# Sixteen modulation pieces moved from ahead of the RWKV products into the steps of the recurrence's chunk chain

## The chip, the cores and the metric

The kernel runs on one core of one Trainium2 chip. The metric is the device time of one execution in microseconds (us), as the median of several runs. Engines: PE (TensorE, with its weight loads as PEld), DVE (VectorE), ACT (ScalarE), POOL (GpSimd), and SP, whose queue only issues transfers.

## What is computed

One inference step of a two-layer trunk over 640 tokens (128 of a prompt, 512 of a latent grid), width 1024, all in f32. Each layer mixes tokens (attention, HGRN2 and a bidirectional RWKV-7 recurrence), projects, normalises, and then routes tokens to 16 experts. The parts that the change touches:

```python
def _modulation(cvec, ada_w, ada_b):
    m = jax.nn.silu(cvec) @ ada_w + ada_b          # ada_w: 1024 x 6144 per layer
    return jnp.split(m[:, None, :], 6, axis=-1)

def _rwkv_scan(r, w, k, v, kk, a, s0):
    def step(s, inp):
        r_t, w_t, k_t, v_t, kk_t, a_t = inp
        s_kk = jnp.einsum('bhvk,bhk->bhv', s, kk_t)
        s = s * w_t[:, :, None, :] - s_kk[..., None] * (kk_t * a_t)[:, :, None, :] + v_t[..., None] * k_t[:, :, None, :]
        return s, jnp.einsum('bhvk,bhk->bhv', s, r_t)

# in a layer
sh1, sc1, g1, sh2, sc2, g2 = mod
x = _layernorm(DEEPNORM_ALPHA * x + g1 * mix, ...)
h2 = x * (1 + sc2) + sh2
```

Of the six modulation rows, sh1 and sc1 (rows 0 and 1) are made elsewhere. Rows 2 to 5 (g1, sh2, sc2, g2) are made inside the RWKV phase, since nothing needs them before the output projection's phase.

## The kernel before

A layer is a list of phases, each a block in which every engine has a hand-written program; order is fixed by the code, and engines meet at semaphores. The change is inside `phase_rwkv`, which runs once per layer (twice in all). In it, in order:

1. Preparation. PE makes small products and transposes (L1705 to L1729); DVE, ACT and POOL build decays and keys for four groups `dp` of 640 tokens (L1914 to L1937, counted by `rw_pre`). DVE then makes the small tensor `G`, clears the states (L1948 to L1950), waits for two exponentials of ACT (`rw_G`), and scales the first states (L1954, L1956).
2. Modulation rows 2 to 5. 16 pieces of `ada_w` of 1 MB each are loaded by SP (L1516) into a ring of four slots. PE multiplies each by the silu of the two condition vectors: `modulate(s)` takes four pieces for a row s, four matmuls with 2 output rows and 512 columns a piece (L1691), then two that add the bias (L1696). ACT copies finished sums from PSUM to `arow` (`gate_rows`, L1567). SP writes them to `mod_d` in HBM and reads them back transposed as `mt`. Two `modulate` calls stand before and two after the bonus products (L1738). PE then waits for all four rows (`ap_row`), and DVE waits for all 16 pieces (`ap_ps`) ahead of its memsets, since the states lie where the ring was.
3. Inverses. 25 rounds of an iteration on five tiles (L1758 to L1800).
4. The chunk chain: ten steps in sequence (`steps`). In step s PE forms the right-hand side with the state (`with_state(2, ...)`, L1839 and L1844); DVE copies it to SBUF (`RH`, L2001); PE makes u (L1861), then the matrices of the next step (L1825, L1830), the state's increment (L1871) and the outputs (`with_state(3, ...)`, L1839 and L1844 again). DVE masks (L1995), adds (L2005) and scales the state (L2010), which lets the next step begin. POOL prepares `VU` per step and in step 3 of its own loop makes the bonus (L1676 to L1679).
5. Normalisation and transposes to the projection's input (L1887), followed by phase_output, whose first half of weights (`first_half`) SP loads behind the inverses (L1528).

PSUM has eight banks `ps[:, 0..7, :]`; u goes to rows 64 to 127 of banks 5 and 6.

Of the kernel before, what the change touches and what calls it, by code (L numbers as in the profile page):

```python
# [28 lines left out]
TILES = NTOK // P  # L29
# [17 lines left out]
C = 64  # L47
# [1025 lines left out]
def phase_attention(e):  # L1073
# [320 lines left out]

ADA_SLOTS, ADA_PIECES = 4, 16
AROWS = (slice(C, C + 2), slice(96, 98))
RWKV_SEMS = (
    "ld_ab", "ld_ap0", "ld_ap1", "ld_ap2", "ld_ap3", "ap_ps", "ap_sum", "ap_row", "ap_out", "ap_in", "ap_t", "ap_col",
    "ld_rw", "rw_wz", "rw_oka", "bo_ev", "bonus", "rw_th", "rw_k0", "rw_ksq", "lo_ps", "lo_ev", "vt_ps", "vt_ev", "kn_ps",
# [7 lines left out]
def phase_rwkv(e):  # L1407
# [5 lines left out]
    T, z = e.part(z, 3, NTOK)  # L1413
# [5 lines left out]
    S0, z = e.part(z, 4, HD)  # L1419
    late = z  # L1420
    VU, z = e.part(z, 2, 8, HD)
# [20 lines left out]
    assert z1 <= e.a1 + 4 * PAD  # L1442
    ada = [e.part(late + n * 2048, 2, 2, 512)[0] for n in range(ADA_SLOTS)]
    assert late + ADA_SLOTS * 2048 <= z
    above = e.a2 + 4 * NCH * 2 * C + 4 * 2 * NTOK
# [52 lines left out]
    def gate_sums(s):  # L1498

        return [ps[r, 7 if s < 2 else 1, :] for r in ((slice(C, C + 2), slice(96, 98)) if s % 2 == 0 else (slice(0, 2), slice(32, 34)))]  # L1500

    with nc.Block() as block:  # L1502
        @block.sync
        def _(sp):
            e.clear_last(sp)
            sp.wait_ge(S["rw_wz"], 1)
            for dr in range(2):
                r = slice(C * dr, C * dr + C)
                sp.dma_start(wwa[r, dr], d["w_wa"][l, r]).then_inc(S["ld_rw"], 16)
            sp.dma_start(g2, d["w_g2"][l]).then_inc(S["ld_rw"], 16)  # L1510
            sp.dma_start(S0, d["s_rw"][l].rearrange("d a p v -> p (d a) v")).then_inc(S["ld_rw"], 16)
            sp.dma_start(abias[C:C + 8], d["ada_b"][l, 2 * DM:].rearrange("(r n) -> r n", n=512)).then_inc(S["ld_ab"], 16)
            for i in range(ADA_PIECES):
                if i >= ADA_SLOTS:
                    sp.wait_ge(S["ap_ps"], i - ADA_SLOTS + 1)
                sp.dma_start(ada[i % ADA_SLOTS].rearrange("p c k n -> p (c k n)"),  # L1516
                             d["ada_w"][l, 2 + i // 4, i % 4 // 2, :, i % 2].rearrange("p c k n -> p (c k n)")
                             ).then_inc(S[f"ld_ap{i % ADA_SLOTS}"], 16)
            sp.wait_ge(S["ap_row"], 8)
            for c, r in enumerate(AROWS):  # L1520
                sp.dma_start(e.mod_d[2:6].rearrange("s g (h k) p -> h g s (k p)", h=2)[c], arow[r]).then_inc(S["ap_out"], 16)
            sp.wait_ge(S["ap_out"], 32)
            sp.dma_start(mt, e.mod_d[2:6].rearrange("s g k p -> (s g k) p")).then_inc(S["ap_in"], 16)
            sp.wait_ge(S["xy"], LVC * TILES)
            k = 0
            for dst in first_half(e):
                n = dst.shape[1]
                sp.dma_start(dst, d["w_out"][l, :, 0, k:k + n, :]).then_inc(S["ld_wo0"], 16)  # L1528
                k += n
            sp.wait_ge(S["rw_fin"], 1)  # L1530
            for dr in range(2):
                for par in range(2):
                    sp.dma_start(o["n_rw"][0, l, dr].rearrange("(a b) v k -> b v a k", a=2)[par],
                                 So[par * HD:(par + 1) * HD, 2 * dr:2 * dr + 2, par * HD:(par + 1) * HD]).then_inc(S["st_rw"], 16)
            sp.wait_ge(S["st_rw"], 64)

        @block.scalar
        def _(act):
# [30 lines left out]
            for dp in range(4):  # L1569
                if dp == 3:  # L1570
                    gate_rows(0)
                act.wait_ge(S["rw_E"], dp + 1)
# [4 lines left out]
            nc.scalar.activation(bon, ps[:, 6, 256:256 + TILES * HH], ACT.Copy).then_inc(S["bo_ev"], 1)  # L1577
            for s in range(1, 4):
                gate_rows(s)
            act.wait_ge(S["rw_G0"], 1)  # L1580
# [17 lines left out]
            for s in range(-1, NS):  # L1598
# [6 lines left out]
                if s + 1 < NS:  # L1605

                    act.wait_ge(S["kb_ps"], s + 2)
                    nc.scalar.activation(KBt[:, (s + 1) % 2], ps[:, 4, :].rearrange("p (a b) -> p a b", a=4), ACT.Copy
                                         ).then_inc(S["kb_sb"], 1)
            act.wait_ge(S["fin_ps"], 1)  # L1610
            nc.scalar.activation(So.rearrange("p a b -> p (a b)"), ps[:, 6, :], ACT.Copy).then_inc(S["rw_fin"], 1)
# [71 lines left out]
        def _(pe):  # L1683
            def modulate(s):

                pe.wait_ge(S["ld_ab"], 16)
                for i in range(4 * s, 4 * s + 4):
                    pe.wait_ge(S[f"ld_ap{i % ADA_SLOTS}"], 16 * (i // ADA_SLOTS + 1))
                    for k in range(2):
                        for c in range(2):  # L1690
                            m = nc.tensor.matmul(gate_sums(s)[c], e.scT[:, 2 * (i % 4) + k, :], ada[i % ADA_SLOTS][:, c, k, :],  # L1691
                                                 start=i % 4 == 0 and k == 0, stop=False, skip_group_check=True)
                    m.then_inc(S["ap_ps"], 1)
                for c in range(2):
                    r = C + 2 * s + c
                    m = nc.tensor.matmul(gate_sums(s)[c], e.ident[C:C + 8, r:r + 1].to_broadcast([8, 2]), abias[C:C + 8],  # L1696
                                         start=False, stop=True, skip_group_check=True)
                m.then_inc(S["ap_sum"], 1)

# [21 lines left out]
            for n in range(TILES):  # L1721
# [8 lines left out]
                m.then_inc(S["vt_ps"], 1)  # L1730
            modulate(0)
            modulate(1)
            pe.wait_ge(S["vt_ev"], 2 * TILES)
# [6 lines left out]
            m.then_inc(S["bo_ps"], 1)  # L1740
            modulate(2)
            modulate(3)
            pe.wait_ge(S["rw_pre"], 4)
            pe.wait_ge(S["bo_ev"], 1)
            pe.wait_ge(S["ap_row"], 8)

# [103 lines left out]
            for s, chunks in enumerate(steps):  # L1850
# [3 lines left out]
                pe.wait_ge(S["m_sb"], 4 * s + 4)  # L1854
                with_state(2, chunks, 0, s, S["rh_ps"])
                pe.wait_ge(S["rh_sb"], s + 1)
                if s:
# [15 lines left out]
                m.then_inc(S["rs_ps"], 1)  # L1873
                with_state(3, chunks, 1, s, S["y_ps"])

            pe.wait_ge(S["rw_sfin"], 1)
            for dp in range(4):
                m = nc.tensor.transpose(ps[:, 6, dp * P:(dp + 1) * P], Sfin[:, dp].rearrange("p a b -> p (a b)"), e.ident[:, :])
# [12 lines left out]
        def _(dve):  # L1891
# [54 lines left out]
            dve.sem_inc(S["rw_G0"], 1)  # L1946
            dve.wait_ge(S["ap_ps"], ADA_PIECES)
            v.add(nc.vector.memset(Sm, 0.0))  # L1948
# [97 lines left out]
def first_half(e):  # L2046

    return e.part(e.a1 + 4 * PAD, 6, 512)[0], e.part(e.a0 + 4 * P * TILES, 2, 512)[0]
# [622 lines left out]
```

## Time and profile before

| | |
|---|---|
| median of 3 runs | 3010.34 us (3006.26 to 3012.44) |
| profiled execution | 3006.61 us, of which span 3004.8 us |
| mean granted TensorE clock | 0.944 of 2.4 GHz |
| PE busy | 2613.5 us (87%) |
| DVE / ACT / POOL busy | 1129.8 / 467.5 / 761.0 us |

The span runs from the first to the last instruction. Busy shares are averages over phases with different limits, so they say little on one phase. The RWKV phase of the first layer lies at 545 to 804 us, that of the second at 2025 to 2282 us.

### The profile page before, as it was taken

Reading aid. Unit: us, or ns where it says so; the run is one execution under the profiler, and the core shown is the slowest. Engines: PE = TensorE matmul, PEld = TensorE weight load, DVE = VectorE, ACT = ScalarE, POOL = GpSimd, SP = SyncE. Lnnn points to the kernel's source line nnn. Section 1 sums busy time; section 2 is a strip of 40 time slices with the busy share of each in tenths; the row PEclk is TensorE's granted clock in tenths of the full one; section 3 lists DMA queues with packets and bytes.
Section 4 is the critical chain, followed back from the end, with each engine's and each line's share of the span. In section 5 each row is a group of like instructions: output and inputs, shape, how many; then the busy total and the mean of one; then the engine's idle time right before and its main releaser. Section 6 shows DMA issues by size and latency. Waiting matters only on the chain. (4 is left out here: it accounts for less than half of the span.)

```text
span 3004.8 us, 72192 instructions
## 1 busy us (share of the span) xinstructions
PE 2613.5 (87%) x32434; PEld 1773.8 (59%) x32434; DVE 1129.8 (38%) x2438; ACT 467.5 (16%) x992; POOL 761.0 (25%) x892
## 2 busy tenths in 40 slices
PE   6999888887675999999889997888977669999994
PEld 3677455467444666666446764553864456666662
DVE  3464356755433111111154724668453321111113
ACT  2100233421110000000031013334211100000001
POOL 1253092343041000000052522903421300000002
PEclk9999899999886999999999999999998789999997
DMA  7010200410345999999730102006005369999984
GB/s 282 15 38 29 76 1 1 182 53 30 120 166 189 387 398 387 397 396 402 293 138 16 43 22 76 1 1 232 4 29 212 141 235 395 395 397 390 398 351 140
DMA packets 76874, 560.56 MB, mean 187 GB/s; under 512 B 14056, under 2 KB 16168, under 8 KB 37656
## 3 DMA queue, kind: packets, MB, share of 16 engines
q1 hardware_dynamic: 70424, 534.97, 44.8%
q0 software_dynamic: 6144, 20.98, 3.1%
q8 instruction: 257, 4.21, 0.6%
q14 instruction: 49, 0.40, 0.0%
HBM read 528.78 MB, written 27.13 MB: 185 GB/s over the span
## 5 line engine op out<-in xcount | busy, mean ns | idle before, releaser
L2473 PEld LDWEIGHTS ps<-arena 128*64 128x64 f32 x16384 | 579.0, 138 | 89.7 <-issue 87.1
L2473 PE MATMUL ps<-arena 128*64 128x80 f32 x16384 | 599.4, 234 | 14.0 <-issue 9.4
L2487 PE MATMUL ps<-arena 128*80 128x512 f32 x1024 | 466.7, 600 | 0.0
L2548 DVE TENSOR_TENSOR arena<-arena,ps 128x160 f32<-128x160 f32 x128 | 41.1, 321 | 721.3 <-ACT arena L2508 721.3
L2487 PEld LDWEIGHTS ps<-arena 128*80 128x80 f32 x1024 | 143.7, 149 | 229.8 <-issue 218.9
L2508 ACT ACTIVATE arena<-ps 128x160 f32<-128x160 f32 x128 | 38.9, 304 | 1007.6 <-PE ps L2473 1007.6
L2234 POOL DMA_INDIRECT sum_d<-arena x32 | 45.6, 1427 | 583.6 <-DVE arena L2540 583.6
L2228 POOL DMA_INDIRECT arena<-h_d,arena x32 | 40.2, 1256 | 499.0 <-DVEq L2523 431.3
L684 PE MATMUL ps<-arena,x_sb 128*128 128x128 f32 (+1 forms) x576 | 158.5, 434 | 0.0
L684 PE MATMUL ps<-arena 128*128 128x512 f32 (+1 forms) x512 | 139.9, 434 | 4.5 <-ACT arena L833 4.5
L2169 PE MATMUL ps<-arena 128*128 128x512 f32 x320 | 141.9, 606 | 2.1 <-PEq L1502 2.1
L684 PEld LDWEIGHTS ps<-arena,x_sb 128*128 128x128 f32 x576 | 88.0, 191 | 69.1 <-issue 68.9
L684 PEld LDWEIGHTS ps<-arena 128*128 128x128 f32 x512 | 77.7, 191 | 65.3 <-issue 60.3
L2169 PEld LDWEIGHTS ps<-arena 128*128 128x128 f32 x320 | 62.0, 195 | 81.1 <-issue 81.1
L1364 DVE TENSOR_REDUCE arena<-ps 128x1 f32<-128x768 f32 (+1 forms) x80 | 65.8, 822 | 95.4 <-PE ps L1199 88.9
L1657 POOL TENSOR_TENSOR arena<-arena,rwl_sb 128x512 f32<-128x512 f32 x50 | 63.7, 1280 | 103.1 <-ACT arena L1587 56.2
L2540 DVE SCALAR_TENSOR_TENSOR arena<-ps,arena 80x512 f32<-80x512 f32 x64 | 45.0, 742 | 112.4 <-PE ps L2487 112.4
L1287 ACT ACTIVATE arena<-ps,arena 128x768 f32<-128x768 f32 (+1 forms) x80 | 63.6, 795 | 134.9 <-DVE arena L1365 112.8
L1032 DVE TENSOR_TENSOR arena<-ps,arena 128x512 f32<-128x512 f32 (+1 forms) x100 | 60.7, 634 | 61.8 <-PE ps L712 59.0
L1318 POOL TENSOR_SCALAR arena<-arena,pcol_sb 128x128 f32<-128x128 f32 x72 | 79.9, 1127 | 0.0
L1133 PE MATMUL ps<-arena 128*128 128x512 f32 (+1 forms) x192 | 59.0, 443 | 23.3 <-DVE arena L1355 23.3
L1212 PE MATMUL ps<-arena 128*64 128x64 f32 x1600 | 64.2, 226 | 16.0 <-DVE arena L1390 15.8
(352 smaller groups left out, 3856.8 us busy)
## 6 DMA issues: line engine op xcount, KB each, us to landing
arena<-in_ex_w SPq DMA_DIRECT2D x128, 2048.0 KB, 15.2
arena<-in_ex_w SPq DMA_DIRECT2D x128, 1024.0 KB, 13.4
arena<-in_ada_w SPq DMA_DIRECT2D x32, 1024.0 KB, 8.0
arena<-in_ada_w SPq DMA_DIRECT2D x8, 2048.0 KB, 16.3
x_sb<-in_w_t SPq DMA_DIRECT2D x18, 512.0 KB, 3.4
arena<-in_w_t SPq DMA_DIRECT2D x16, 512.0 KB, 6.2
x_sb<-in_x SPq DMA_DIRECT2D x2, 2560.0 KB, 18.3
h_d<-x_sb SPq DMA_DIRECT2D x10, 512.0 KB, 2.6
```

The lines of the kernel that those rows point to most:

```text
L684: i = nc.tensor.matmul(dst[:, 0:c1 - c0], w[:, k, :], e.hT[:, k, c0:c1], start=k == 0, stop=k == KD - 1)
L1032: nc.vector.tensor_tensor(am[:, u % 2, at].rearrange("p (b n) -> p b n", b=rep), src.rearrange("p (b n) -> p b n", b=rep), hgf[:, dr:dr + ...
L1133: i = nc.tensor.matmul(ps[:, 7, 0:c1 - c0], uq[:, k, h * P:(h + 1) * P], cqT[:, k, c0:c1], start=k == 0, stop=k == 2)
L1212: m = nc.tensor.matmul(ps[c * C:(c + 1) * C, 6, (i % 2) * DV:(i % 2 + 1) * DV], pT[:, i % 2, k * P + c * C:k * P + (c + 1) * C], V[:, c0 / ...
L1287: nc.scalar.activation(pr[:, i % 2, 0:c1 - c0], sc[:, 0:c1 - c0], ACT.Exp, bias=negm[:, i:i + 1], scale=SCALE, accum_out=rsum[:, i:i + 1]) ...
L1318: c.add(nc.gpsimd.tensor_scalar(shifted[:, 1 + by, c0:c1], e.rwT[:, n, q0:q0 + c1 - c0], scale[:, n:n + 1], None, ALU.mult))
L1364: v.link(nc.vector.reduce_max(negm[:, i:i + 1], sc[:, 0:c1 - c0], AX))
L1657: nc.gpsimd.tensor_tensor(Mj[:, n % 4], raw[:, t], e.rwl[:, :, j + 2:j + 3, :].to_broadcast([P, 2, HH, C]), ALU.mult).then_inc(S["mj"], 1)
L2169: m = nc.tensor.matmul(ps[:, 2 * (t % 4) + n, :], e.mixT[:, k, t * P:(t + 1) * P], half, start=k == 0, stop=k == KD - 1)
L2234: e.nc.gpsimd.indirect_dma_start(e.sum_d, bass.IndirectOffsetOnAxis(ap=mem["iu"][:, x:x + 1], axis=0), mem["yR"][:, x % 2, :], None, compu ...
L2473: m = nc.tensor.matmul(gated(j)[c * 64:(c + 1) * 64, f, a, :], w13[q % WG][:, a, k, f * P + c * 64:f * P + (c + 1) * 64], xT[:, x % 2, k, ...
L2487: m = nc.tensor.matmul(rows_out(x, h), he[:, x % 2, f, :], w2[:, q % WP, f % 2, h * 512:(h + 1) * 512], start=f == 0, stop=f == KD - 1)
```

## The change

The ring has three slots instead of four, in other memory: slot 0 above the region that the inverses use, slots 1 and 2 in the region of `X` and `Mj`, which are dead once the inverses are done. `modulate` takes one piece instead of four, and PE calls it twice a step of the chunk chain: behind the right-hand side and behind the outputs. The sums go to banks 5 and 6, rows 0 to 1 and 32 to 33. ACT copies a finished row in steps 2, 4, 6 and 8. SP loads the first half of `w_out` only when all 16 pieces are used, and writes and reads back the rows after that. The work is the same in number and kind.

```diff
-ADA_SLOTS, ADA_PIECES = 4, 16
+ADA_SLOTS, ADA_PIECES = 3, 16
...
-    ada = [e.part(late + n * 2048, 2, 2, 512)[0] for n in range(ADA_SLOTS)]
+    ada = [e.part(at, 2, 2, 512)[0] for at in (z1 + 2048, z1, z - 2048)]
...
-        return [ps[r, 7 if s < 2 else 1, :] for r in ((slice(C, C + 2), slice(96, 98)) if s % 2 == 0 else (slice(0, 2), slice(32, 34)))]
+        return [ps[r, 5 + s % 2, :] for r in (slice(0, 2), slice(32, 34))]
...
             for i in range(ADA_PIECES):
-                if i >= ADA_SLOTS:
+                if i == 0:
+                    sp.wait_ge(S["vt_ps"], TILES)
+                    sp.wait_ge(S["ga_ps"], 1)
+                    sp.wait_ge(S["bo_ps"], 1)
+                elif i == 1:
+                    sp.wait_ge(S["xy"], LVC * TILES)
+                elif i >= ADA_SLOTS:
                     sp.wait_ge(S["ap_ps"], i - ADA_SLOTS + 1)
...
+            sp.wait_ge(S["ap_ps"], ADA_PIECES)
+            k = 0
+            for dst in first_half(e):
+                n = dst.shape[1]
+                sp.dma_start(dst, d["w_out"][l, :, 0, k:k + n, :]).then_inc(S["ld_wo0"], 16)
+                k += n
             sp.wait_ge(S["ap_row"], 8)
...
-            sp.wait_ge(S["xy"], LVC * TILES)
-            k = 0
-            for dst in first_half(e):
...
-                if dp == 3:
-                    gate_rows(0)
...
-            for s in range(1, 4):
-                gate_rows(s)
...
+                if s >= 2 and s % 2 == 0:
+                    gate_rows(s // 2 - 1)
...
-            def modulate(s):
...
+            def modulate(i):
+
+                s = i // 4
+                if i == 0:
+                    pe.wait_ge(S["ld_ab"], 16)
+                if i % 4 == 0 and s >= 2:
+                    pe.wait_ge(S["ap_row"], 2 * (s - 1))
+                pe.wait_ge(S[f"ld_ap{i % ADA_SLOTS}"], 16 * (i // ADA_SLOTS + 1))
+                for k in range(2):
+                    for c in range(2):
+                        m = nc.tensor.matmul(gate_sums(s)[c], e.scT[:, 2 * (i % 4) + k, :], ada[i % ADA_SLOTS][:, c, k, :],
+                                             start=i % 4 == 0 and k == 0, stop=False, skip_group_check=True)
+                m.then_inc(S["ap_ps"], 1)
+                if i % 4 == 3:
+                    for c in range(2):
+                        r = C + 2 * s + c
+                        m = nc.tensor.matmul(gate_sums(s)[c], e.ident[C:C + 8, r:r + 1].to_broadcast([8, 2]), abias[C:C + 8],
+                                             start=False, stop=True, skip_group_check=True)
+                    m.then_inc(S["ap_sum"], 1)
...
-            modulate(0)
-            modulate(1)
...
-            modulate(2)
-            modulate(3)
             pe.wait_ge(S["rw_pre"], 4)
             pe.wait_ge(S["bo_ev"], 1)
-            pe.wait_ge(S["ap_row"], 8)
...
                 with_state(2, chunks, 0, s, S["rh_ps"])
+                if 0 <= 2 * s - 1 < ADA_PIECES:
+                    modulate(2 * s - 1)
                 pe.wait_ge(S["rh_sb"], s + 1)
...
                 with_state(3, chunks, 1, s, S["y_ps"])
+                if 2 * s < ADA_PIECES:
+                    modulate(2 * s)
 
             pe.wait_ge(S["rw_sfin"], 1)
+            pe.wait_ge(S["ap_row"], 8)
...
             dve.sem_inc(S["rw_G0"], 1)
-            dve.wait_ge(S["ap_ps"], ADA_PIECES)
             v.add(nc.vector.memset(Sm, 0.0))
```

On PE, between preparation and the inverses, this stood before (L1691 are the pieces' products, L1696 the bias, L1738 the bonus products, L1758 the first products of the inverses):

```order
L1729 MATMUL ps<-ident_sb,arena 128x128 x2
L1691 MATMUL ps<-arena,scT 2x512 x16
L1696 MATMUL ps<-arena,ident_sb 2x512 x2
L1691 MATMUL ps<-arena,scT 2x512 x16
L1696 MATMUL ps<-arena,ident_sb 2x512 x2
L1738 MATMUL ps<-blk_sb,arena 128x2 x10
L1691 MATMUL ps<-arena,scT 2x512 x16
L1696 MATMUL ps<-arena,ident_sb 2x512 x2
L1691 MATMUL ps<-arena,scT 2x512 x16
L1696 MATMUL ps<-arena,ident_sb 2x512 x2
L1758 MATMUL ps<-arena 64x64 x64
```

Now only the bonus products are left between the transposes and the inverses. On PE in the chunk chain, from the outputs of step 1 to the matrices made in step 2, it is now as follows (L1841 and L1846 are L1839 and L1844 of before, L1697 and L1703 are L1691 and L1696, L1865 is L1861, L1827 is L1825):

```order
L1841 MATMUL ps<-arena 64x128 x2
L1846 MATMUL ps<-arena 64x64 x4
L1697 MATMUL ps<-arena,scT 2x512 x4
L1841 MATMUL ps<-arena 64x128 x2
L1846 MATMUL ps<-arena 64x64 x4
L1841 MATMUL ps<-arena 64x128 x2
L1846 MATMUL ps<-arena 64x64 x4
L1697 MATMUL ps<-arena,scT 2x512 x4
L1703 MATMUL ps<-arena,ident_sb 2x512 x2
L1865 MATMUL ps<-arena 64x64 x8
L1827 MATMUL ps<-arena 128x128 x8
```

One piece stands between a step's outputs and the next step's right-hand side, and one between the right-hand side and u; behind every fourth piece the two bias matmuls follow, always at the place ahead of u (steps 2, 4, 6 and 8). Piece 0 is in step 0, piece 15 in step 8.

On SP the loads of the phase stand as follows now (names in brackets are what an issue waits for; some names are of other phases that share a semaphore):

```order
L1511 DMA arena<-in_ada_b 8x512
L1521 DMA arena<-in_ada_w 128x2048 [waits ld_m2,ld_gw0,vt_ps]
L1521 DMA arena<-in_ada_w 128x2048 [waits hg_q]
L1521 DMA arena<-in_ada_w 128x2048
L1521 DMA arena<-in_ada_w 128x2048 [waits ap_ps] x13
L1528 DMA arena<-in_w_out 128x3072 [waits ap_ps]
L1528 DMA arena<-in_w_out 128x1024
L1532 DMA mod_d<-arena 2x4x512 [waits ap_row]
L1532 DMA mod_d<-arena 2x4x512
L1534 DMA arena<-mod_d 64x128 [waits ap_out]
```

The second and third load wait for the end of the inverses, the other 13 for a used piece, and the two loads of `w_out` now stand ahead of the rows' way out and back instead of behind it.

## Rows read from the trace of the kernel before

**Rows 1.** Stretches: length; busy of PE, PEld, DVE, ACT, POOL; clock; DMA share, GB/s
```profile
573.00:616.50 43.50, 38.31 (x167) 8.79 (x165) 38.41 (x50) 16.24 (x26) 16.19 (x9) 0.92 0.75 290
703.50:787.00 83.50, 59.97 (x921) 53.48 (x922) 46.51 (x97) 12.48 (x30) 21.79 (x28) 0.92 0.07 27
```

**Rows 2.** Timeline of PE around the modulation: start, length, line, [idle before <-releaser]
```profile
573.05 7.04 PE L1691 MATMUL ps<-arena,scT 128*2 128x512 f32 x32
580.02 1.02 PE L1696 MATMUL ps<-arena,ident_sb 8*2 8x512 f32 x4
...
616.50 1.98 PE L1758 MATMUL ps<-arena 64*64 64x64 f32 x64 [1.39 <-ACT arena L1567]
```

**Rows 3.** Timeline of DVE at the end of the preparation, layer one
```profile
611.05 0.78 DVE L1945 TENSOR_TENSOR arena<-arena 128x2 f32<-128x2 f32 x4
614.34 0.48 DVE L1948 MEMSET arena<- 128x512 f32 x1 [2.51 <-PE ps L1691]
...
616.98 0.18 DVE L1954 COPY arena<-arena 64x40 f32<-64x40 f32 x1 [1.52 <-issue]
...
618.68 0.75 DVE L1965 TENSOR_TENSOR arena<-ps,rwl_sb 128x256 f32<-128x256 f32 x2 [0.50 <-PE ps L1758]
```

**Rows 4.** The same in layer two
```profile
2092.50 0.78 DVE L1945 TENSOR_TENSOR arena<-arena 128x2 f32<-128x2 f32 x4
...
2097.39 0.76 DVE L1965 TENSOR_TENSOR arena<-ps,rwl_sb 128x256 f32<-128x256 f32 x2 [0.22 <-DVE arena L1956]
```

**Rows 5.** Timeline of PE, chain step 4 of layer one and the next one's start
```profile
744.98 0.44 PE L1839 MATMUL ps<-arena 128*64 128x128 f32 x4 [1.42 <-DVEq L2016]
...
745.71 0.40 PE L1844 MATMUL ps<-arena 128*64 128x64 f32 x8
746.66 0.68 PE L1861 MATMUL ps<-arena 64*64 64x64 f32 x16 [0.55 <-DVE arena L2001]
...
750.57 0.40 PE L1844 MATMUL ps<-arena 128*64 128x64 f32 x8
752.39 0.44 PE L1839 MATMUL ps<-arena 128*64 128x128 f32 x4 [1.42 <-DVEq L2016]
```

**Rows 6.** PE at the starts of steps 1, 2, 3 and 9, layer one
```profile
713.75 0.44 PE L1839 MATMUL ps<-arena 128*64 128x128 f32 x4 [1.42 <-DVEq L2016]
...
723.36 0.44 PE L1839 MATMUL ps<-arena 128*64 128x128 f32 x4 [2.10 <-DVEq L2016]
...
733.82 0.70 PE L1839 MATMUL ps<-arena 128*64 128x128 f32 x4 [4.49 <-DVEq L2016]
...
781.60 0.44 PE L1839 MATMUL ps<-arena 128*64 128x128 f32 x4 [1.02 <-DVEq L2016]
```

**Rows 7.** PE at the starts of steps 1, 2, 3 and 9, layer two
```profile
2193.50 0.44 PE L1839 MATMUL ps<-arena 128*64 128x128 f32 x4 [1.42 <-DVEq L2016]
...
2201.58 0.44 PE L1839 MATMUL ps<-arena 128*64 128x128 f32 x4 [2.10 <-DVEq L2016]
...
2212.53 0.44 PE L1839 MATMUL ps<-arena 128*64 128x128 f32 x4 [3.42 <-DVEq L2016]
...
2259.42 0.44 PE L1839 MATMUL ps<-arena 128*64 128x128 f32 x4 [1.02 <-DVEq L2016]
```

**Rows 8.** Timeline of DVE and POOL in step 2, layer one
```profile
729.49 4.22 DVE L2010 TENSOR_TENSOR arena<-arena 128x256 f32<-128x256 f32 x2 [0.47 <-PE ps L1844]
...
722.94 2.38 POOL L1676 TENSOR_TENSOR arena<-arena 128x1280 f32<-128x1280 f32 x1
...
730.92 2.51 POOL L1679 TENSOR_TENSOR arena<-arena,prow_sb 128x1280 f32<-128x1280 f32 x1
```

**Rows 9.** Busy time and granted clock, stretches of steps 1 and 3
```profile
715.00:721.00 6.00, 5.58 (x66) 5.12 (x68) 2.47 (x6) 1.25 (x3) 0.00 (x0) 0.72 0.00 0
733.00:742.00 9.00, 7.63 (x68) 7.04 (x68) 3.39 (x8) 1.25 (x3) 1.83 (x4) 0.50 0.01 2
```

**Rows 10.** Transfers issued from 548 to 620 us: size, median us to landing
```profile
arena<-in_ada_w SPq DMA_DIRECT2D x16, 1024.0 KB, 7.8
```

More of the change, by code:

```diff
@@ L1392, in _ @@
             e.done("dve", v)
-ADA_SLOTS, ADA_PIECES = 4, 16
+ADA_SLOTS, ADA_PIECES = 3, 16
 AROWS = (slice(C, C + 2), slice(96, 98))
 RWKV_SEMS = (
-    "ld_ab", "ld_ap0", "ld_ap1", "ld_ap2", "ld_ap3", "ap_ps", "ap_sum", "ap_row", "ap_out", "ap_in", "ap_t", "ap_col",
+    "ld_ab", "ld_ap0", "ld_ap1", "ld_ap2", "ap_ps", "ap_sum", "ap_row", "ap_out", "ap_in", "ap_t", "ap_col",
     "ld_rw", "rw_wz", "rw_oka", "bo_ev", "bonus", "rw_th", "rw_k0", "rw_ksq", "lo_ps", "lo_ev", "vt_ps", "vt_ev", "kn_ps",
@@ L1419, in phase_rwkv @@
     S0, z = e.part(z, 4, HD)
-    late = z
     VU, z = e.part(z, 2, 8, HD)
@@ L1442, in phase_rwkv @@
     assert z1 <= e.a1 + 4 * PAD
-    ada = [e.part(late + n * 2048, 2, 2, 512)[0] for n in range(ADA_SLOTS)]
-    assert late + ADA_SLOTS * 2048 <= z
+    ada = [e.part(at, 2, 2, 512)[0] for at in (z1 + 2048, z1, z - 2048)]
+    assert z1 + 2 * 2048 <= e.a2
     above = e.a2 + 4 * NCH * 2 * C + 4 * 2 * NTOK
@@ L1523, in _ @@
             sp.dma_start(mt, e.mod_d[2:6].rearrange("s g k p -> (s g k) p")).then_inc(S["ap_in"], 16)
-            sp.wait_ge(S["xy"], LVC * TILES)
-            k = 0
-            for dst in first_half(e):
-                n = dst.shape[1]
-                sp.dma_start(dst, d["w_out"][l, :, 0, k:k + n, :]).then_inc(S["ld_wo0"], 16)
-                k += n
             sp.wait_ge(S["rw_fin"], 1)
@@ L1683, in _ @@
         def _(pe):
-            def modulate(s):
[L1686 to L1698, printed above, removed]
+            def modulate(i):
[16 more added lines that the diff above has]
+                    m.then_inc(S["ap_sum"], 1)
             pe.wait_ge(S["rw_th"], 1)
```

## The prediction, made before the changed kernel ran

> **What bounds the kernel now.** I read the stretches first, then the timelines of the engines that meet there. In the preparation of layer one [rows 1] PE and DVE are both busy some 38 of 43.5 us. DVE is the one that sets the pace: its four rounds over 640 tokens run without a pause, and PE multiplies pieces beside them. So most of the pieces' time is hidden already; what sticks out is the tail. PE starts the inverses at 616.50 [rows 2], while DVE ended its last work for them, L1945, at 611.05 + 0.78 = 611.83 [rows 3]. Behind it DVE waits 2.51 us for the last piece (L1948), and another 1.52 ahead of L1954 for two exponentials that ACT can make only behind its copies of the rows.
>
> In the chain [rows 1] PE is busy 60 of 83.5 us, and no other engine is near that. A step of 7.41 us [rows 5] is one ring of dependences, and PE idles twice in it: 0.55 us ahead of u (for DVE's copy of the right-hand side) and 1.42 us ahead of the next step (for the scaled state). The chain is therefore set by PE's queue plus these two gaps. Two places differ. In step 2 the gap before step 3 is 4.49 us [rows 6] and 3.42 us [rows 7]: DVE's two scalings take 4.22 us in all, and end only when POOL's bonus (722.94 to 733.43) has ended [rows 8]. And in some steps the granted clock is at 1.2 GHz for a while: wholly so from 733 to 742, part of the time around 715 to 721 [rows 9], in both cases after a stretch with much idle time on PE.
>
> **What is taken away at the front.** In layer one DVE's memsets could follow at 611.9. There are three, about 1.1 us together (two of 0.48 [rows 3] and a small one). ACT's exponentials fit beside them, as ACT has no row to copy there any more. L1954 then starts at about 613.0, and the first masks (L1965, 618.68) 1.3 us later, since DVE needs from 616.98 until about 618.2 for the work between: 614.3. PE's first products need 1.98 us at the slow clock and start when the keys are ready, near 611, so they are done by 613. Gain: 4.4 us. In layer two L1945 ends at 2093.28 and the masks start at 2097.39 [rows 4]; 2093.28 + 1.1 + 1.3 + 0.1 for handovers gives 2095.8. Gain: 1.6 us. Together 6.0 us. Bounds: nothing, if something that I don't see holds the first products up, and 8 us if handovers were free and the slow clock ended sooner.
>
> **What a piece costs in the chain.** Four pieces take 580.02 - 573.05 = 6.97 us at the fast clock [rows 2], so one takes 1.74; the bias adds 0.96 (the next instruction follows the start of L1696 by about that; the row shows 1.02 with the end of its last matmul). The groups of the right-hand side start 0.24 us apart (744.98 to 745.71 holds three [rows 5]), so PE is free at 745.95. A piece ends at 747.7 where u began at 746.66: it costs 1.05 us, not 1.74. With the bias it costs 2.0. Behind the outputs PE is free at 750.57 + 0.24 = 750.8; the piece ends at 752.55, the next step began at 752.39: 0.2 us, since DVE needs that gap anyway. Everything behind on PE shifts with u (matrices, increment, outputs), and DVE and ACT with it; nobody catches up, as PE has no other gap in the step.
>
> **How it adds up.** Up to step 3 (the first three steps):
> - Step 1 carries piece 0 ahead of it (0.2) and piece 1 inside (1.05). In layer one it took 723.36 - 713.75 = 9.61 us at a partly slow clock [rows 6, 9], in layer two 8.08 [rows 7]. With its gaps filled I expect 8.08 in both: layer one -1.5 + 1.25 = -0.3, layer two +1.25.
> - Step 2 carries pieces 2 to 4 and a bias, but its end hangs on POOL's bonus, which starts when step 1's outputs are there. The work delays DVE's scalings by 2.0 us in a wait of over 3, so I count nothing for it. If that cover were gone it would cost 2.0 us a layer.
>
> Steps 3 to 8: six pieces ahead of u (6.3), three biases in steps 4, 6 and 8 (2.9), five pieces behind outputs (1.0) make 10.2 us a layer. Against it stands the clock. Six warm steps are 5 x 7.41 + 7.0 (step 8 ends with 1.02 idle instead of 1.42 [rows 6], 0.4 less) = 44.05 us. Layer one took 781.60 - 733.82 = 47.78 [rows 6], layer two 2259.42 - 2212.53 = 46.89 [rows 7]. With the gaps filled I expect nearly no falls of the clock, so 3.7 and 2.8 us come back: +6.5 and +7.4.
>
> Sum: -6.0 - 0.3 + 1.25 + 6.5 + 7.4 = +8.9 us.
>
> **What I cost at nothing.** The ring: a slot that piece 2s leaves is needed again for piece 2s + 3, a step (8.7 us) and a right-hand side (1.0) later; a 1 MB load lands 7.8 us after its issue with the queue full [rows 10], and here at most two are in flight. The cover is 1.9 us; a landing of 11 us would cost over 1 us a step. ACT's copies (two of 0.6, an estimate from a 512-wide copy) lie between two steps' work of ACT. SP now issues the 2 MB of `w_out` first, then the rows' way out and back behind them: all of it lies beside steps 8 and 9 and the normalisation; if it were late, PE's transposes and ACT behind it would be too, at an estimated 3 us a layer at most.
>
> The mid-step price has bounds of its own. If u could run beside the piece's last pair of matmuls, it falls by 0.4 (a pair every 0.43 us); at the slow clock it would be 1.74 more. I take 1.05, as every row of the trace in which a piece precedes other work at the fast clock shows the follower behind it.
>
> **Rivals.**
> 1. *Faster: the pieces run beside the chain.* The pieces' sums lie in rows 0 to 1 and 32 to 33, u in rows 64 to 127. If PE worked on both at once, pieces and biases ahead of u would cost nothing: outside step 2 that is 14 x 1.05 + 6 x 0.96 = 20.5 us, and the sum falls to -11.6: 2995 to 2999 us. For it: pieces are already done in pairs, 32 matmul records in 7.04 us at a mean length of 0.59. Against it: a piece reads all 128 input rows, and u starts only when issued behind it. It decides (faster by over 6 us) if a piece with its share of bias costs under 0.4 us. The Trainium skill (TensorE: Matmul & The Clock Gate, Part 3: Packing small matmuls) says that matmuls whose outputs lie in distinct column groups run concurrently, while they start and end in program order; by that rule only the last pair would overlap u, and the sum would be some 5 us lower. The pairs agree with it.
> 2. *The clock doesn't come back.* A piece has two output columns, and PE may count as little active in it. Against it: PE stayed at the fast clock through the first four pieces [rows 2]. Then 3.7 + 2.8 + 1.5 us aren't regained, +16.9, and in a slow stretch a piece costs twice: +17 to +22, 3024 to 3029.
> 3. *The front doesn't gain*, because the clock, idle so long, starts the inverses slow and the first rounds hang on PE: +6, 3021 to 3025.
> 4. *The ring starves*: 1 to 2 us in 13 half steps a layer, 3035 and up.
>
> **How the numbers follow.** The profiled execution took 3006.61 us, 3.7 below the median of the runs shown, 3010.34. From the first the sum gives 3015.5, from the second 3019.2; I predict 3017, between them. Chances: this forecast 0.60, rival 1 0.08, rival 2 0.14, rival 3 0.10, rival 4 0.04, something else 0.04. The forecast's own range is 3010 to 3023 (mid-step price 0.6 to 1.3, one to three falls of the clock between steps 2 and 3, where some 2 us of idle remain). To hold 8 in 10 it is widened upward into rivals 2 and 3: 3009 to 3026. A measurement tells 0.2%, 6 us, from no change. The forecast lies a little above that line: of its 0.60, 0.37 are slower and 0.23 are the same; rivals 2 to 4 are nearly all slower; rival 1 half faster, half the same.
>
> **What would show it.** Right: L1965's successor near 614.3 in layer one; a piece of about 1.8 us ahead of each u, and steps of 8.7 us (odd) and 9.6 us (even from 4 on) instead of 7.41; no clock below full from step 3 to 8; step 3 starting close behind POOL's last bonus operation. Wrong: idle time of PE ahead of a piece with a transfer as releaser (rival 4), u starting less than a piece behind the right-hand side (rival 1), a chain clock as before, 0.92 (rival 2), or the first masks of layer one after 616 (rival 3).

## The result, and the profile after

The changed kernel took 3025.4 us (median of 4 runs, 3023.69 to 3029.61), the kernel before, on the same chip, 3009.7 us (median of 4, 3006.26 to 3012.44). The ratio is 1.0058 (95%: 1.0042 to 1.0073): slower, by about 15.7 us. Forecast were 3017 us, which is 6.7 above the median then known (3010.34), and a sum of 8.9. The slowdown was foreseen and the time lies inside the range, but the loss is 1.8 times the sum and 2.3 times the step to 3017.

The profiled execution took 3023.69 us. Its stretches, beside those of before [rows 1], with the inverses' stretch between them (length; busy of PE, PEld, DVE, ACT, POOL; clock; DMA share, GB/s):

```profile
573.00:616.50 43.50, 8.08 (x97) 7.36 (x96) 41.58 (x55) 14.04 (x25) 18.87 (x11) 0.55 0.07 25
616.50:703.50 87.00, 75.64 (x2509) 74.28 (x2511) 42.60 (x68) 17.56 (x33) 40.21 (x36) 0.95 0.02 4
703.50:787.00 83.50, 80.67 (x962) 48.11 (x960) 41.45 (x90) 15.59 (x35) 21.93 (x28) 1.00 0.59 203
```

The pieces have moved: 8.08 us of PE in the preparation instead of 38.31, and in the chain 80.67 us of 83.5 instead of 59.97. The chain's clock is full throughout (1.00, before 0.92). PE's waits in the chain show how little slack is left. First the kernel before, then the changed one (what waited, for whom: us in total, times, longest):

```profile
PE ps L1839 <- DVEq L2016: 16.1, 9, 4.5
PE ps L1861 <- DVE arena L2001: 5.5, 10, 0.6
```

```profile
PE ps L1841 <- DVEq L2022: 1.3, 2, 1.0
PE ps L1865 <- DVE arena L2007: 0.5, 1, 0.5
```

These 21.6 us of waiting became 1.8. In the chain of after, PE has become the bound.

**Where the time went.** The table comes from the timelines. "Masks" is DVE's first mask operation, "matrices" PE's first matrices of the chain, both from the first load of the phase; "chain" runs from the right-hand side of step 0 to that of step 9.

| us | before, layer 1 / 2 | after, layer 1 / 2 | difference |
|---|---|---|---|
| phase to masks | 71.09 / 68.19 | 68.09 / 66.81 | -3.00 / -1.38 |
| masks to matrices | 84.92 / 85.97 | 85.31 / 86.94 | +0.39 / +0.97 |
| chain | 75.23 / 73.29 | 83.57 / 83.56 | +8.34 / +10.27 |
| chain to the readout | 18.63 / 18.69 | 18.64 / 18.69 | 0 |

The front gives 3.0 us, the chain takes 18.6, together 15.6. The two spans differ by 17.1 (3021.9 and 3004.8). The other 1.5 us lie in parts that the change doesn't touch; the first layer's phase alone begins 1.73 us later (549.32 against 547.59). In the other runs below it begins anywhere from 546.45 to 550.05, so 1.5 us there can't be put down to the change.

**The chain, step by step** (us from one right-hand side to the next; what was forecast for steps 3 to 8 is 7.41 + 0.2 + 1.05, with 0.96 more where a bias stands, and 0.4 less in step 8 with no piece behind it):

| step | 0 | 1 | 2 | 3 | 4 | 5 | 6 | 7 | 8 |
|---|---|---|---|---|---|---|---|---|---|
| before, layer 1 | 7.38 | 9.61 | 10.46 | 11.16 | 7.41 | 7.40 | 7.40 | 7.41 | 7.00 |
| before, layer 2 | 7.37 | 8.08 | 10.95 | 8.76 | 7.40 | 7.40 | 8.93 | 7.40 | 7.00 |
| forecast | 7.4 | 9.3 | 10.5 | 8.7 | 9.6 | 8.7 | 9.6 | 8.7 | 9.0 |
| after, layer 1 | 7.70 | 9.28 | 10.94 | 8.92 | 9.87 | 8.92 | 9.87 | 8.92 | 9.15 |
| after, layer 2 | 7.69 | 9.29 | 10.93 | 8.92 | 9.87 | 8.92 | 9.87 | 8.92 | 9.15 |

PE in steps 3 and 4 of layer one, where [rows 5] show step 4 of before (start, length, line, [idle before <-releaser]; L1697 is a piece, L1703 the bias, L1841 and L1846 a right-hand side or the outputs, L1865 is u):

```profile
733.41 0.44 PE L1841 MATMUL ps<-arena 128*64 128x128 f32 x4 [1.00 <-DVEq L2022]
...
734.13 0.40 PE L1846 MATMUL ps<-arena 128*64 128x64 f32 x8
734.46 1.89 PE L1697 MATMUL ps<-arena,scT 128*2 128x512 f32 x8
736.28 0.68 PE L1865 MATMUL ps<-arena 64*64 64x64 f32 x16
...
740.18 0.40 PE L1846 MATMUL ps<-arena 128*64 128x64 f32 x8
740.51 1.89 PE L1697 MATMUL ps<-arena,scT 128*2 128x512 f32 x8
742.33 0.44 PE L1841 MATMUL ps<-arena 128*64 128x128 f32 x4
...
743.38 1.88 PE L1697 MATMUL ps<-arena,scT 128*2 128x512 f32 x8
745.20 1.02 PE L1703 MATMUL ps<-arena,ident_sb 8*2 8x512 f32 x4
746.15 0.68 PE L1865 MATMUL ps<-arena 64*64 64x64 f32 x16
```

From 733.41 on no row carries an idle time: everything is queue. From the right-hand side's start to u it is now 736.28 - 733.41 = 2.87 us instead of 1.68 (746.66 - 744.98 in [rows 5]), so the mid-step piece costs 1.19, not 1.05. From the outputs' last group to the next step it is 742.33 - 740.18 = 2.15 instead of 752.39 - 750.57 = 1.82, so the piece behind the outputs costs 0.33, not 0.2. Two small things make both prices larger: a piece alone takes 1.82 us from its start to the follower's (734.46 to 736.28), where four in a row take 1.74 each [rows 2], and it starts 0.33 behind the group before it, not 0.24. The bias costs 0.95, as forecast. The 1.82 could have been read from the kernel before, where a piece that had waited for its load stands alone ahead of its bias (612.27 to 614.09):

```profile
612.27 1.89 PE L1691 MATMUL ps<-arena,scT 128*2 128x512 f32 x8 [0.58 <-DMA arena<-in_ada_w]
614.09 1.02 PE L1696 MATMUL ps<-arena,ident_sb 8*2 8x512 f32 x4
```

DVE at the same place as [rows 3], and POOL beside it:

```profile
612.78 0.78 DVE L1952 TENSOR_TENSOR arena<-arena 128x2 f32<-128x2 f32 x4
613.84 0.48 DVE L1954 MEMSET arena<- 128x512 f32 x1 [0.28 <-DVE arena L1952]
...
615.00 0.18 DVE L1960 COPY arena<-arena 64x40 f32<-64x40 f32 x1
615.09 0.48 DVE L1962 TENSOR_TENSOR arena<-arena 64x128 f32<-64x128 f32 x2
615.60 1.18 DVE L1960 COPY arena<-arena 64x40 f32<-64x40 f32 x1
616.70 0.49 DVE L1962 TENSOR_TENSOR arena<-arena 64x128 f32<-64x128 f32 x2
617.41 0.76 DVE L1971 TENSOR_TENSOR arena<-ps,rwl_sb 128x256 f32<-128x256 f32 x2 [0.22 <-DVE arena L1962]
```

```profile
615.48 1.26 POOL L1660 TENSOR_TENSOR arena<-arena,rwl_sb 128x512 f32<-128x512 f32 x1 [23.92 <-ACT arena L1588]
```

The waits of 2.51 and 1.52 us of [rows 3] are gone: the memset starts 0.28 behind L1952. But the second of two equal copies takes 1.18 us where the first takes 0.18, and where both took 0.18 before (the first is in [rows 3]). It ends at 616.78, just as POOL's product ends (615.48 + 1.26 = 616.74). In the kernel before that product started at 619.43, behind the masks; with PE's first products no longer late it starts 5.7 us earlier, counted from the start of the phase, and falls on DVE's copies. The masks stand 3.85 us behind the end of L1952 (613.56), against 6.85 behind that of L1945 before (618.68 - 611.83): 3.0 won, where 4.4 were forecast. In layer two the same distance went from 4.11 to 3.84 only (2101.40 to 2105.24), with a second copy of 1.18 us there too: 0.3 won, where 1.6 were forecast. That the masks of layer two come 1.38 earlier in the table is due to the preparation ahead of L1952, which was 1.1 us shorter.

### The profile page after: what moved, and what is told of

Read it like the earlier page. It is cut to its first block and busy times, and to the rows that moved or that the text cites. A ratio compares the mean times of both kernels' runs of the same rounds, so it can differ in the third digit from the quotient of the medians.

```text
span 3021.9 us, 72192 instructions
## 1 busy us (share of the span) xinstructions
PE 2604.7 (86%) x32434; PEld 1768.1 (59%) x32434; DVE 1132.7 (37%) x2438; ACT 466.6 (15%) x992; POOL 759.1 (25%) x892
## 6 DMA issues: line engine op xcount, KB each, us to landing
x_sb<-in_x SPq DMA_DIRECT2D x2, 2560.0 KB, 18.6
```

## The experiments

Line numbers are of each kernel's own source. Nine runs, on chips where the kernel before ran beside them. Runs 1 to 4 and 9 leave out part of the modulation's work or of its weights, so their outputs are not the layer's.

**1 to 3: which part of a piece costs.** Each of these keeps every instruction, wait, load and its order in the changed kernel and lets some pieces and biases multiply 2 of their 512 columns. The piece's edit (the bias has the same slice; the condition is true for all, for odd i, for even i):

```diff
-                        m = nc.tensor.matmul(gate_sums(s)[c], e.scT[:, 2 * (i % 4) + k, :], ada[i % ADA_SLOTS][:, c, k, :],
+                        w = slice(0, 2 if (True) else 512)
+                        m = nc.tensor.matmul(gate_sums(s)[c][:, w], e.scT[:, 2 * (i % 4) + k, :], ada[i % ADA_SLOTS][:, c, k, w],
```

*All pieces small.* 

> The changed kernel with all 16 pieces and the bias multiplied over 2 columns instead of 512 (rows 2 to 5 are then not the modulation; all loads, waits and copies stay). Theory A, the pieces cost what PE's queue is held for: the chain, from the start of step 0's right-hand side to that of step 9, falls from 83.6 us in both layers to 73 to 76, with falls of the clock back as before the change; the time is that of before less the front's 3 us, 3005 to 3010. Theory B, the 1 MB loads or ACT's copies during the chain slow its engines: the chain stays over 79 us and the time over 3016.

Measured: 3003.62 us (10 runs), ratio 0.9986 (0.9977 to 0.9996). The chain takes 73.43 and 74.01 us, as before the change, not 83.57. Its stretch, then PE around step 5:

```profile
703.50:787.00 83.50, 61.72 (x1028) 54.56 (x1025) 47.61 (x100) 17.98 (x41) 21.91 (x28) 0.91 0.59 206
```

```profile
743.72 0.25 PE L1698 MATMUL ps<-arena,scT 128*2 128x2 f32 x8
745.21 0.44 PE L1843 MATMUL ps<-arena 128*64 128x128 f32 x4 [1.24 <-DVEq L2024]
...
746.26 0.25 PE L1698 MATMUL ps<-arena,scT 128*2 128x2 f32 x8
746.88 0.68 PE L1867 MATMUL ps<-arena 64*64 64x64 f32 x16 [0.38 <-DVE arena L2009]
```

A small piece starts and ends in the gap, and the step stays at 7.40. So the extra waits, the placement and the loads (still a DMA share of 0.59) cost nothing that shows: the chain's loss is PE's time over the 512 columns. With the idle time the clock falls again (0.91), and steps with a fall take 1.5 to 2.6 us more. The time lies 1.4 us under the range expected. The run also shows roughly what the emptied front is worth with nothing set against it: 4.6 us against the median of before (3008.25), with an interval from 1 to 7.

*Only the pieces behind the outputs whole.* 

> Only the odd pieces (ahead of u) and the biases over 2 columns; the even ones behind the outputs stay whole. Theory A: an even piece costs 0.33 us over the gap that is there, so the chain is 75 to 77 us and the time 3007 to 3012. Rival: the even pieces cost as much as the odd ones, 80 us and 3018.

Measured: 3006.1 us (10 runs), ratio 0.9994 (0.9983 to 1.0004). Steps 4 to 7 take 7.72 or 7.73: 0.32 for a piece there. The chain takes 74.70 and 74.68. Both it and the time lie just under the ranges expected, which began at 75 and 3007.

*Only the pieces and biases ahead of u whole.* 

> Only the even pieces (behind the outputs) over 2 columns; odd ones and biases stay whole. Theory A: 1.19 us for a piece and 0.95 for a bias remain, the chain is 81 to 82.5 us and the time 3019 to 3023. Rival: below 79 us and below 3016, if the even pieces are the dearer ones.

Measured: 3023.04 us (4 runs), ratio 1.0049 (1.0032 to 1.0066). Odd steps take 8.59 = 7.40 + 1.19, even ones 9.55, the chain 81.63 and 81.60. The two prices add up to the changed kernel's: 7.40 + 0.32 + 1.19 = 8.91, measured 8.92. Over a layer the one place costs little against e1 (74.7 against 73.4 to 74.0) and the other nearly all (81.6).

**4: the loads.** The changed kernel without 13 of the 16 loads of a layer and the waits that pace them.

```diff
             if i >= ADA_SLOTS:
-                    sp.wait_ge(S["ap_ps"], i - ADA_SLOTS + 1)
+                    continue
...
-                pe.wait_ge(S[f"ld_ap{i % ADA_SLOTS}"], 16 * (i // ADA_SLOTS + 1))
+                pe.wait_ge(S[f"ld_ap{i % ADA_SLOTS}"], 16)
```

> Only three pieces are loaded, and all 16 products read them again (rows 2 to 5 are then not the modulation); 13 of 16 loads of 1 MB in each layer's chain are left out. Theory A: the loads are hidden, the chain stays at 83.6 us and the time at 3023 to 3027. Theory B, transfers slow the chain: the chain falls by 2 us or more a layer, the time below 3021.

Measured: 3027.83 us (4 runs), ratio 1.0069 (1.0051 to 1.0088), not to be told from the changed kernel. The stretch of the chain:

```profile
703.50:787.00 83.50, 80.67 (x964) 48.22 (x960) 41.26 (x90) 15.36 (x35) 21.93 (x28) 1.00 0.11 38
```

38 GB/s instead of 203, the same 80.67 us of PE, chains of 83.57 and 83.56. The 13 transfers beside the chain cost nothing. The time is 0.8 above the range expected, not below it, as theory B would have it.

**5: the collision at the front.** POOL's first product of the inverses waits until DVE's memsets and copies are done.

```diff
             pool.wait_ge(S["rw_bon"], 2)
+            pool.wait_ge(S["sm"], 1)
```

> The changed kernel, and POOL starts its first product of the inverses only when DVE's work on the first states is done (a wait of POOL for the semaphore that DVE sets there). Theory A, in the changed kernel POOL's earlier start blocks a DVE copy of 0.18 us for 1.0 us: the copy takes 0.18 us again, and the masks start 0.8 to 1.0 us earlier after L1952 in each layer; the chain is as it is; time 1 to 2 us lower than 3025, hard to tell by time alone. Rival: the copy is slow for another reason and stays at 1.18 us, or the block moves to the next DVE operation in SBUF and nothing is gained at the start of the second tile's masks.

Measured: 3021.12 us (4 runs), ratio 1.0043 (1.0029 to 1.0058). The intervals of this ratio and the changed kernel's overlap, so the runs alone don't prove the gain; the timeline of DVE does show the mechanism:

```profile
613.16 0.18 DVE L1961 COPY arena<-arena 64x40 f32<-64x40 f32 x1
613.25 0.49 DVE L1963 TENSOR_TENSOR arena<-arena 64x128 f32<-64x128 f32 x2
613.97 0.76 DVE L1972 TENSOR_TENSOR arena<-ps,rwl_sb 128x256 f32<-128x256 f32 x2 [0.22 <-DVE arena L1963]
614.87 0.98 DVE L1977 TENSOR_TENSOR arena<-arena,rwl_sb 128x512 f32<-128x512 f32 x1
```

```profile
614.04 1.27 POOL L1661 TENSOR_TENSOR arena<-arena,rwl_sb 128x512 f32<-128x512 f32 x1 [24.93 <-DVEq L1966]
```

With POOL later the copy takes 0.18 again, in both layers, and the masks come 3.63 us behind the start of the last operation of the preparation instead of 4.63. Some 0.3 us of it are lost again: POOL now meets L1977, which takes 0.98 instead of 0.69. The matrices come at 151.80 and 152.22 us, against 153.40 and 153.75, but this is not all the wait's doing: in layer one 1.3 of the 1.6 us are a shorter preparation (the last operation starts at 62.14 instead of 63.46).

**6: another place in the step.** The odd pieces, with their biases, stand behind u and the transposes, ahead of the increment.

```diff
-                if 0 <= 2 * s - 1 < ADA_PIECES:
-                    modulate(2 * s - 1)
...
+                if 0 <= 2 * s - 1 < ADA_PIECES:
+                    modulate(2 * s - 1)
```

> The changed kernel with the odd pieces (and biases) behind the next step's matrices instead of ahead of u. Theory A: the idle 0.55 to 0.6 us ahead of u is no longer used, so an odd piece costs 1.8 instead of 1.2 us: steps 3 and 5 are 9.5 us instead of 8.92, the chain 87 to 88 us, the time 3031 to 3035. Rival: ahead of u the piece delays DVE and ACT more than behind, and the steps get shorter or stay.

Measured: 3034.55 us (4 runs), ratio 1.0089 (1.0074 to 1.0103). The chain takes 89.29 us in both layers, odd steps 9.74 and even ones 10.69. PE in step 3 of this kernel:

```profile
752.27 0.68 PE L1863 MATMUL ps<-arena 64*64 64x64 f32 x16 [0.55 <-DVE arena L2007]
...
753.98 0.66 PE L1832 MATMUL ps<-ident_sb,arena 128*128 128x128 f32 x4
754.56 1.89 PE L1697 MATMUL ps<-arena,scT 128*2 128x512 f32 x8
756.38 1.16 PE L1875 MATMUL ps<-arena 128*128 128x128 f32 x8
```

The wait of 0.55 ahead of u is back, and the piece is paid in full: 9.74 - 7.40 - 0.33 = 2.0, with the 1.82 of its own length. This is a little above what I had expected, and the chain of 89.29 is 1.3 above its range. It shows what the gap ahead of u did for the changed kernel: a piece there hides 0.6 to 0.8 us of itself.

**7 and 8: most of the pieces back, the last four in the chain.** In the kernel before, the last pieces of the preparation are paced by their loads: in [rows 3] DVE waits for the last one, and run 9 shows the pace. So twelve pieces are multiplied beside the preparation, and four are multiplied in the first three steps of the chain, where step 2 has cover: 12, 13 and 15 behind the outputs of steps 0, 1 and 2, and 14 ahead of u in step 2. Load 12 is still issued in the preparation, where nothing waits for it any more; loads 13 and 14 are issued at the end of the inverses, load 15 when piece 12 is used. The loads of `w_out` stand behind them, as in the change. SP in layer one, loads 12, then 13 and 14:

```profile
597.56 0.33 SPq L1531 DMA_DIRECT2D arena<-in_ada_w  x1
...
697.43 0.80 SPq L1531 DMA_DIRECT2D arena<-in_ada_w  x2
```

(This diff, its core, is against the kernel before.)

```diff
+                if s == 2:
+                    piece(14)
                 pe.wait_ge(S["rh_sb"], s + 1)
...
                 with_state(3, chunks, 1, s, S["y_ps"])
+                if s < 3:
+                    piece((12, 13, 15)[s])
...
-            dve.wait_ge(S["ap_ps"], ADA_PIECES)
+            dve.wait_ge(S["ap_ps"], 12)
```

> The kernel before with only row 5's four pieces in the chain: pieces 0 to 11 in the preparation and the ring of four as before; piece 12 behind the outputs of step 0, 13 behind those of step 1, 14 ahead of u in step 2, 15 and the bias behind the outputs of step 2, in the dead memory of the change. Theory A: the preparation hides 12 pieces, steps 1 and 2 have idle time for three more, and piece 12 costs 0.3 us. Masks start 3 us earlier than before in layer one and 1 us in layer two, the chain is 73.5 to 75.5 us: 3 to 5 us faster than before, ratio 0.9983 to 0.9990. Rival: step 2 can't hold 1.2 + 2.8 us and becomes over 12 us, no gain.

Measured: 2998.45 us (5 runs, 2994.74 to 2999.25), ratio 0.9965 (0.9952 to 0.9978): it beats both kernels, the one before (3008.06 beside it) by 9.6 us. The masks come at 65.95 and 65.91 us (before 71.09 and 68.19), and the chain takes 73.99 and 71.82 us. That is more than the 3 to 5 us expected. In the profiled executions, which differ by 12.3, the way from the preparation's last operation to the masks gives 5.3 (3.63 us in both layers, against 7.63 and 4.89), and the chain 2.7, mostly falls of the clock that don't come. The rest lies in the preparation (2.2) and the inverses (2.8), both of which vary by as much between runs of other kernels (some 0.7 goes the other way elsewhere). So no more than about 8 us are shown to come from the move. PE at the end of step 2 and the start of step 3, and DVE's scalings of step 2 beside it:

```profile
723.85 1.89 PE L1707 MATMUL ps<-arena,scT 128*2 128x512 f32 x8
725.66 1.02 PE L1713 MATMUL ps<-arena,ident_sb 8*2 8x512 f32 x4
727.21 0.44 PE L1860 MATMUL ps<-arena 128*64 128x128 f32 x4 [0.53 <-DVEq L2042]
```

```profile
724.07 3.03 DVE L2036 TENSOR_TENSOR arena<-arena 128x256 f32<-128x256 f32 x2 [0.48 <-PE ps L1865]
```

Two pieces and a bias have gone into step 2, PE still waits 0.53 us for DVE, and the step takes 10.47 and 10.48 us, against 10.46 and 10.95 before. Only piece 12 costs something: step 0 takes 8.33 and 7.70 us, against 7.38; the 8.33 hold 0.56 us of idle time ahead of the piece for which the profile shows no releaser.

*The same with POOL held back as in run 5:*

```diff
             pool.wait_ge(S["rw_bon"], 2)
+            pool.wait_ge(S["sm"], 1)
```

> The kernel of e7 with POOL's late start of e5. Theory A: another 1 to 2 us, ratio 0.9977 to 0.9987. Rival: the same as e7 within the interval.

Measured: 2998.29 us (8 runs), ratio 0.9968 (0.9956 to 0.9979), the same as run 7, as the rival had it; the 1 to 2 us of theory A didn't come. In run 7 the copy took 0.18 us anyway, as POOL started its product at 614.44, behind the copies. The wait is worth something only where the two meet.

**9: PE's work or the loads at the tail?** The kernel before, with the last four pieces over 2 columns.

```diff
-                            m = nc.tensor.matmul(gate_sums(s)[c], e.scT[:, 2 * (i % 4) + k, :], ada[i % ADA_SLOTS][:, c, k, :],
+                            w = slice(0, 2 if i >= 12 else 512)
+                            m = nc.tensor.matmul(gate_sums(s)[c][:, w], e.scT[:, 2 * (i % 4) + k, :], ada[i % ADA_SLOTS][:, c, k, w],
```

> The kernel before with its last four pieces multiplied over 2 columns (row 5 is then not the modulation), all loads as before: what sets the tail that sticks out of the preparation. Theory A, the loads and PE set it together: the last four pieces arrive 2.5 us apart, so in layer two, where PE waited for each of them, the masks still start 68 us after the phase's start (less 0.5 to 1), and in layer one, where PE was late from a slow clock, 1 to 2 us earlier; time 1 to 2 us lower, not to be told from before. Rival: PE's products alone set it, and the masks start at 66 to 67 us in both layers, 4 us gained in all.

Measured: 3009.52 us (10 runs), ratio 1.0005 (0.9994 to 1.0016): no gain, where theory A had 1 to 2 us. PE at the tail in layer two, first of the kernel before, then of this one:

```profile
2086.31 1.89 PE L1691 MATMUL ps<-arena,scT 128*2 128x512 f32 x8 [0.51 <-DMA arena<-in_ada_w]
2088.80 1.89 PE L1691 MATMUL ps<-arena,scT 128*2 128x512 f32 x8 [0.60 <-DMA arena<-in_ada_w]
2091.26 1.89 PE L1691 MATMUL ps<-arena,scT 128*2 128x512 f32 x8 [0.58 <-DMA arena<-in_ada_w]
```

```profile
2089.57 0.25 PE L1692 MATMUL ps<-arena,scT 128*2 128x2 f32 x8 [3.07 <-DMA arena<-in_ada_w]
2092.03 0.25 PE L1692 MATMUL ps<-arena,scT 128*2 128x2 f32 x8 [2.21 <-DMA arena<-in_ada_w]
2094.49 0.25 PE L1692 MATMUL ps<-arena,scT 128*2 128x2 f32 x8 [2.22 <-DMA arena<-in_ada_w]
```

Pieces start 2.46 to 2.49 us apart with 1.89 us of PE's work as with 0.25: in layer two the loads set the tail, one of 1 MB each 2.5 us. From the start of the first piece to that of the last it is 37.27 us, against 36.75 before.

Layer one is less clean, and went against the expectation. The masks come at 74.57 us, not 1 to 2 us before 71.09 but 3.5 behind it. PE began its first piece 2.8 us later in this run (28.23 us behind the start of the phase, against 25.46), and there is a longer wait in the tail:

```profile
613.87 0.25 PE L1692 MATMUL ps<-arena,scT 128*2 128x2 f32 x8 [4.41 <-DMA arena<-in_ada_w]
```

A load can be issued only when PE has freed its slot, so PE's earlier lateness comes back as a wait for a load. From the first piece to the last it is 40.73 us, against 39.22: here too nothing is gained by taking PE's work out of the tail. What has to leave the tail for the front to gain are loads that something there waits for; run 7 shows that the last four pieces are enough.

## Why the prediction was wrong

The mechanism was the one forecast: a shorter front, and a longer chain bound by PE's queue. The size failed, in two terms of the sum: the front's gain was taken twice as large as it was, and the price of a piece in the chain too small. The profiled executions differ by 17.1 us where the sum has 8.9; the table shows where the 8.2 between them lie.

| term | forecast | measured | off by |
|---|---|---|---|
| front, both layers, to the chain's start | -6.0 | -3.0 | 3.0 |
| steps 0 to 2, both layers | +0.95 | +0.47 + 1.51 = +2.0 | 1.0 |
| steps 3 to 8, both layers | +13.9 | +7.87 + 8.76 = +16.6 | 2.7 |
| elsewhere | 0 | +1.5 | 1.5 |

- **The front was mis-sized: half its gain didn't come.** The waits named went away, as forecast. The step that failed is the one that put the masks "1.3 us later" than L1954. What released PE's first products early released POOL early too, and POOL's product (615.48 to 616.74) held DVE's copy up, so the masks came 2.41 us later (615.00 to 617.41), in both layers. Run 5 shows the cause by taking the meeting away: 0.18 instead of 1.18, and masks 1.0 earlier. The handovers were taken too small as well: 0.28 ahead of the memset and 0.22 ahead of the masks, where 0.1 were counted. From the end of L1952 to the masks it is 3.85 and 3.84 us, where the prediction had 2.5 in both layers: 2.7 lost. The other 0.3 are the balance of two things that weren't in the prediction, a preparation 1.1 us shorter in layer two and inverses 0.4 and 1.0 longer. No run isolates these; the preparation's last operation starts anywhere from 61.98 to 64.53 us in the runs, and the length from masks to matrices varies more than that between runs (82.93 in layer one of run 7, 87.74 in layer two of run 3). My bounds of 0 and 8 held the 3.0; the value taken in them was too high.
- **The price of a piece was mis-sized.** 1.05 and 0.2 were taken from a run of four pieces (1.74 each) and from the 0.24 between groups of one kind. A piece alone takes 1.82 to its follower and starts 0.33 behind what precedes it, so the two prices are 1.19 and 0.33. In steps 3 to 8 that is 6 x 0.14 + 5 x 0.13 = 1.5 us a layer, 3.0 in both, and 2.7 are missing. Runs 2 and 3 measured each price alone, 0.32 and 1.19.
- **Step 0 was left out.** It carries piece 0 behind its outputs, which the prediction counted as 0.2 in step 1; it costs 0.32 in step 0, and step 1 costs 1.2 (9.28 against 8.08), not 1.05.
- **Step 2's cover held.** Its pieces and the bias add nothing in layer two (10.93 against 10.95) and 0.48 in layer one (10.94 against 10.46); run 1, whose pieces take no time, has both values too (10.94 and 10.45), so the 0.48 is not theirs. PE waited 1.00 us for DVE ahead of step 3, so PE was not what set it. What did is DVE's pair of scalings, held up by POOL's bonus, as in [rows 8]; POOL's row, then DVE's:

```profile
730.03 2.45 POOL L1682 TENSOR_TENSOR arena<-arena,prow_sb 128x1280 f32<-128x1280 f32 x1
```

```profile
730.74 2.56 DVE L2016 TENSOR_TENSOR arena<-arena 128x256 f32<-128x256 f32 x2 [0.48 <-PE ps L1846]
```

- **The clock came back, as forecast.** From 6.5 us of falls in steps 3 to 8 of both layers to none: the six steps take 55.65 and 55.65 us, and 44.05 + 6 x 1.19 + 3 x 0.95 + 5 x 0.33 = 55.7. Rival 2 is out. Run 1 is the counterpart: the same instructions over 2 columns, the idle gaps left, and a clock of 0.91 over the chain.
- **The ring and the transfers cost nothing**, as forecast (run 4; no row of PE in the chain waits for a transfer). Rival 4 is out.
- **Rival 1, pieces beside the chain, is out.** u starts 1.82 us after the piece, 0.07 ahead of the end that the row gives it. The Trainium skill (TensorE: Matmul & The Clock Gate, Part 3: Packing small matmuls) says that matmuls on distinct column groups run concurrently but start and end in program order. The trace agrees with the order; the overlap of 0.4 us with the last pair, which I had worked out from it, is not in the rows.
- **Rival 3** had named masks after 616 in layer one as its mark, and they came at 617.41, or 615.7 with the later phase taken off. Its cause was another one: the masks wait for DVE's own L1962, not for PE, whose first products had ended at 614.50 (612.51 + 1.99). The slow clock that it spoke of was there all the same: from 3 us ahead of the masks to 2 behind them the granted clock was 0.50 in both layers, against 0.58 and 0.85 before. Whether it is part of the 1.0 us by which the inverses of layer two are longer stays open.
- **The number.** 3017 lay between the sum on the profiled execution's time and the sum on the median. The kernel before ran again at a median of 3009.7, so the sum would have made 3018.6; the lower base accounts for 1.6 of the 8.4 us between 3017 and 3025.4.

## What to carry to other kernels

Before work is moved out of a stretch, find out what paces it there: here the tail waited for 1 MB loads, so moving the last four pieces brought the whole front gain (3.63 us from the preparation's last operation to the masks, as in run 5), and the other twelve cost chain time for nothing. In a chain whose steps are one ring of dependences, filling a gap of 0.5 us with 1.8 us of work costs the rest, however warm the clock gets; a wait on another engine that is several us long (step 2) takes the work for free. When a release comes earlier, look at every engine that it releases, and what each of them then runs into.

## What the chip showed that was not expected

- VectorE's copy of 64x40 elements took 1.18 us instead of 0.18 when GpSimd had begun a product of two SBUF operands 0.12 us earlier, and ended when that ended; held apart by a wait it took 0.18 (run 5). The Trainium skill (SBUF — State Buffer, SBUF: two separate sides) says that the two engines share one pair of ports, which VectorE needs for an operation with two SBUF inputs or in a two-port mode, that the one that starts first has the pair for its whole instruction, and that the other blocks. The traces agree: the copy ends with GpSimd's product, and the scalings, which read two SBUF operands, take 2.56 us in step 2 beside POOL's bonus.
- A group of matmuls alone costs more than in a row of its own kind: 1.82 against 1.74 us a piece, and a piece starts 0.33 us behind a right-hand side's last group, where such groups follow one another at 0.22 to 0.27. What of it is the change of shape and what the standing alone, no run separates.
- With idle gaps of 0.55 and 1.42 us in a step of 7.4 the clock was full in most steps and fell in some. In layer two before the change it fell in step 6 (granted clock 0.66 from 2237 to 2242), behind steps with no other gaps than these at a clock of 1.00. Over the chain it was 0.92 so, 0.91 with gaps of 0.38 and 1.24 (run 1), and 1.00 with hardly any idle time.
